# Last two steps of a triangular inverse on 32x32 and 64x64 squares, with other changes around the expert stage, in a one-core decoder layer

### What is the reference?

```python
# gated delta rule, chunks of 64 tokens, 4 heads: the unit lower triangle that is inverted
lmat = jnp.where(strict, jnp.einsum('bhncd,bhnsd->bhncs', k_beta, k) * decay, 0.0)
amat = lmat + jnp.eye(C, dtype=f32)
sol = lax.linalg.triangular_solve(amat, rhs, left_side=True, lower=True, unit_diagonal=True)
...
x = layer_norm(DEEPNORM_ALPHA * x + h, ln2_g[l], ln2_b[l])
# experts
logits = (xt @ router_w + router_b).astype(jnp.float32)
top_val, top_idx = lax.top_k(logits, TOP_K)            # TOP_K = 4 of 32
gate = jax.nn.softmax(top_val, axis=-1)
...
h = clamped_swiglu(xb @ w_gate[e] + b_gate[e], xb @ w_up[e] + b_up[e])
y = h @ w_down[e] + b_down[e]
x = layer_norm(DEEPNORM_ALPHA * x + y_sum, ln3_g[l], ln3_b[l])
```

### What was edited?

It has four parts. The two levels of the inverse are computed on the squares that change alone: M32 and X32 on 32x32 squares, M64 and X64 on 64x64 squares, out of the transposed triangle LT itself, so that the masks and GpSimd's products BT go; results are written negated into X and XT, and the first memory key unit km0 is split round them. The second layer norm of token half 1 is done on VectorE in two fused operations for each half, before and behind the choice of experts, and no longer by ScalarE, GpSimd and VectorE; the gather into expert 0's block waits for that norm only ahead of its second token half. SyncE waits for `order_ready`, set before the block table is made; the counts are made after the first of four steps and not the second; the sums acc2 and acc3 start behind expert 0's gate and up products. In the last block TensorE makes 8 products of the identity ahead of the wait for the second half of gate and up weights, and 11 ahead of the down products.

```diff
@@ -136,13 +122,8 @@
     u += [("dqk0", "A"), ("vtok0", "D"), ("vtok1", "D")]
     u += [("KK0", "D"), ("KK1", "D"), ("KQ0", "D"), ("KQ1", "D"), ("ktok0", "D"), ("ktok1", "D"), ("dqk1", "A")]
     u += [("LT0", "A"), ("LT1", "A"), ("dqk2", "A"), ("dqk3", "A"), ("dv0", "A"), ("dv1", "A")] + [(f"memT{i}", "A") for i in range(4)]
-    for level in range(FIRST_LEVEL, LEVELS):
-        u += [(f"M{level}_0", "A"), (f"M{level}_1", "A")]
-        for g in range(TB):
-            if level < LEVELS - 1:
-                u += [(f"X{level}_{g}", "D")]
-            u += [(f"XT{level}_{g}", "D")]
-        u += LEVEL_FILL[level]
+    u += [("M32", "A"), ("X32", "D"), ("km0", "A"), ("M64", "A"), ("sc0_0", "D"), ("sc0_1", "D"), ("X64", "D")]
+    u += [("km1", "A"), ("sc1_0", "D"), ("sc1_1", "D"), ("aT0", "A")]
     u += [("U0", "A"), ("U1", "A"), ("WT", "A"), ("sc2_0", "D"), ("sc2_1", "D"), ("S", "A"), ("O0", "A"), ("aT1", "A")]
     u += [("WS", "D"), ("sc3_0", "D"), ("sc3_1", "D"), ("km2", "A"), ("aT2", "A"), ("O1", "A")]
     u += [("km3", "A"), ("aT3", "A"), ("vm0", "A"), ("OD0", "A"), ("OD1", "A"), ("vm1", "A")]
@@ -153,14 +134,14 @@
     u += [("oT1", "A"), ("pT3", "A"), ("oT2", "A"), ("oT3", "A"), ("rw", "D")]
     u += [("wo0", "D"), ("wo2", "D"), ("x2T0", "A"), ("wo1", "D"), ("x2T2", "A"), ("x2T1", "A"), ("wo3", "D")]
     u += [("rt0", "D"), ("x2T3", "A"), ("rt1", "D"), ("acc0", "kept"), ("pos", "D"), ("acc1", "kept"), ("xg0", "A")]
-    u += [("acc2", "kept"), ("acc3", "kept"), ("xgT0", "A"), ("cum", "D"), ("etab", "D"), ("GT", "A")]
+    u += [("xgT0", "A"), ("cum", "D"), ("etab", "D"), ("acc2", "kept"), ("acc3", "kept"), ("GT", "A")]
     return u
 
 
 UNITS = unit_table()
 UNIT_AT = {name: i for i, (name, _) in enumerate(UNITS)}
 N_UNITS = len(UNITS)
-LAST_USE = {"xgT0": "pos", "cum": "rt1", "etab": "x2T3", "GT": "etab"}
+LAST_USE = {"xgT0": "pos", "cum": "rt1", "etab": "x2T3", "GT": "etab", "acc2": "wo3", "acc3": "rt0"}
 
 
 def bank_at(name):
@@ -341,6 +320,8 @@
         M, G, pos = (take(64) for _ in range(3))
         assert at[0] <= 704
 
+        LOW_HIGH = [(slice(64 * i, 64 * i + 32), slice(64 * i + 32, 64 * i + 64)) for i in range(2)]
+
         def row_b(v, n, k):
 
             return v.unsqueeze(2).broadcast_to([P, n, k])
@@ -537,7 +517,7 @@
             load_first(D1)
             sp.wait_ge(ln_ready, 5)
             load_role(D1, 1, odd=True)
-            sp.wait_ge(tab_ready, 1)
+            sp.wait_ge(order_ready, 1)
 
             def blocks_through(p, ahead=0):
 
@@ -613,16 +593,6 @@
                 last = pool.tensor_tensor(diag[rows, :, :], ident[rows, rows].unsqueeze(1).broadcast_to([32, PAIRS, 32]),
                                           L[rows, :, rows], ALU.subtract)
             last.then_inc(diag_ready, 1)
-            pool.drain()
-
-            wait_emptied(pool, "LT1")
-            pool.wait_ge(ld_lev, 16)
-            for level in range(FIRST_LEVEL, LEVELS):
-                if level == FIRST_LEVEL:
-                    wait_emptied(pool, "vtok1")
-                else:
-                    pool.wait_ge(unit_filled, UNIT_AT[f"M{level - 1}_1"] + 1)
-                pool.tensor_tensor(BT, LT, tile_b(levT[level], PAIRS, P), ALU.mult).then_inc(bt_ready, 1)
 
 
             def root(i, v):
@@ -643,11 +613,6 @@
 
             root(6, rstd_fin[0])
             root(7, rstd_fin[1])
-            pool.wait_ge(ld_ln, 64)
-            pool.wait_ge(scaled_x, 1)
-            pool.tensor_tensor(x3[:, 1, 0:HALF], x3[:, 1, 0:HALF], ln_g[:, 0:HALF], ALU.mult)
-            pool.drain()
-            pool.tensor_tensor(x3[:, 1, 0:HALF], x3[:, 1, 0:HALF], ln_b[:, 0:HALF], ALU.add).then_inc(ln_ready, 1)
 
             pool.sem_inc(y_copied, 1)
             pool.sem_inc(gselT_ready, 1)
@@ -784,18 +749,18 @@
 
             for i in range(4):
                 empty_T("memT", i, memT)
-            for level in range(FIRST_LEVEL, LEVELS):
-                for g in range(TB):
-                    empty(f"M{level}_{g}", M1[:, 4 * g:4 * g + 4, :], as3(4))
-                if level == FIRST_LEVEL:
-                    empty_km(0)
-                    diff_exp(0, 0)
-                    diff_exp(0, 1)
-                else:
-                    empty_km(1)
-                    empty_aT(0)
-                    diff_exp(1, 0)
-                    diff_exp(1, 1)
+            ps = filled("M32")
+            for low, high in LOW_HIGH:
+                last = act.activation(M1[high, :, low], ps[high, 0:256].rearrange("p (g s) -> p g s", g=PAIRS), ACT.Copy)
+            last.then_inc(act_emptied, 1)
+            empty_km(0)
+            empty("M64", M1[64:128, :, 0:64], lambda ps: ps[64:128, :].rearrange("p (g s) -> p g s", g=PAIRS))
+            diff_exp(0, 0)
+            diff_exp(0, 1)
+            empty_km(1)
+            empty_aT(0)
+            diff_exp(1, 0)
+            diff_exp(1, 1)
             for g in range(TB):
                 empty(f"U{g}", u_sb[:, 4 * g:4 * g + 4, :], as3(4))
             empty("WT", wT, as3(4))
@@ -873,14 +838,10 @@
             ps = filled("x2T3")
             act.activation(x2T[1][:, 4:6, :], ps[:, 0:256].rearrange("p (k t) -> p k t", k=2), ACT.Copy).then_inc(x2T3_first, 1)
             act.activation(x2T[1][:, 6:8, :], ps[:, 256:512].rearrange("p (k t) -> p k t", k=2), ACT.Copy).then_inc(act_emptied, 1)
-            act.wait_ge(offset_in, 1)
-            for h in range(2):
-                part = x3[:, 1, h * HALF:(h + 1) * HALF]
-                act.activation(part, part, ACT.Identity, scale=rstd_fin[1], bias=offset).then_inc(scaled_x, 1)
+            empty("xg0", xg_sb, lambda ps: ps[:, 0:256])
+            empty("xgT0", xgT, lambda ps: ps[:, 0:256].rearrange("p (v h u s) -> p v h u s", v=2, h=2, u=2))
             act.wait_ge(rt_in, 1)
             act.activation(expl, expl, ACT.Exp).then_inc(rt_exp, 1)
-            empty("xg0", xg_sb, lambda ps: ps[:, 0:256])
-            empty("xgT0", xgT, lambda ps: ps[:, 0:256].rearrange("p (v h u s) -> p v h u s", v=2, h=2, u=2))
             empty("GT", gselT, lambda ps: ps[:, 0:256])
 
             def block_copies(n):
@@ -1059,6 +1020,13 @@
             def dv_unit(b):
                 token_major(f"dv{b}", xT, b, lambda k: dv_w[:, k, :], 0)
 
+            def km_part(ps, i, j):
+                w, c = through(7, 8), 2 * i + j
+                for k in range(KC):
+                    last = pe.matmul(ps[:, j * SEQ:(j + 1) * SEQ], w(k)[:, c * P:(c + 1) * P], memT[:, k, :],
+                                     start=(k == 0), stop=(k == KC - 1))
+                return last
+
             def km_unit(i):
                 channel_major(f"km{i}", through(7, 8), (2 * i, 2 * i + 1), memT)
 
@@ -1118,38 +1086,49 @@
             for i in range(4):
                 transpose_block(f"memT{i}", mem3[:, i // 2, :], range(4 * (i % 2), 4 * (i % 2) + 4))
 
+            wait_emptied(pe, "LT1")
             pe.wait_ge(x_init, 1)
-            for level in range(FIRST_LEVEL, LEVELS):
-                pe.wait_ge(bt_ready, level - FIRST_LEVEL + 1)
-                for g in range(TB):
-                    if level > FIRST_LEVEL:
-                        need(f"X{level - 1}_{g}", f"XT{level - 1}_{g}")
-                    per_head(f"M{level}_{g}", lambda o, h: pe.matmul(o, BT[:, 4 * g + h, :], X[:, 4 * g + h, :],
-                                                                   start=True, stop=True))
-                pe.wait_ge(xt_init, 1)
-                for g in range(TB):
-                    need(f"M{level}_{g}")
-                    if level < LEVELS - 1:
-                        per_head(f"X{level}_{g}", lambda o, h: pe.matmul(o, XT[:, 4 * g + h, :], M1[:, 4 * g + h, :],
-                                                                       start=True, stop=True))
-                    per_head(f"XT{level}_{g}", lambda o, h: pe.matmul(o, M1[:, 4 * g + h, :], XT[:, 4 * g + h, :],
-                                                                    start=True, stop=True))
-                if level == FIRST_LEVEL:
-                    need("dqk3")
-                    scores(0)
-                    used_up(1, "dv1")
-                    need("memT3")
-                    arrived(7)
-                    arrived(8)
-                    km_unit(0)
-                else:
-                    scores(1)
-                    km_unit(1)
-                    attention_T(0)
-
-
+            ps = begin("M32")
+            for g in range(PAIRS):
+                for low, high in LOW_HIGH:
+                    last = pe.matmul(ps[high, 32 * g:32 * g + 32], LT[low, g, high], X[low, g, low], start=True, stop=True)
+            last.then_inc(unit_filled, 1)
+            need("memT3")
+            arrived(7)
+            arrived(8)
+            bank_km0 = begin("km0")
+            km_part(bank_km0, 0, 0)
+
+            pe.wait_ge(xt_init, 1)
+            need("M32")
+            ps = begin("X32")
+            for g in range(PAIRS):
+                for low, high in LOW_HIGH:
```

(125 more changed lines are left out.)

### Where does the old version spend its time?

How to read it: one execution, slowest core, us unless ns; L and a number is a source line. 1 busy time by engine, 2 the same in 40 slices (tenths; PEclk the granted TensorE clock), 3 DMA queues, 4 the chain that set the end, 5 groups by cost and what they waited for, 6 DMA issues and landing times.

```text
span 1236.8 us, 19624 instructions
## 1 busy us (share of the span) xinstructions
PE 1081.9 (87%) x7507; PEld 490.9 (40%) x7508; DVE 319.3 (26%) x980; ACT 190.4 (15%) x434; POOL 30.7 (2%) x36
## 2 busy tenths in 40 slices
PE   8999999999898999788887969797979797888884
PEld 6776874965332333223232323232323232222221
DVE  1757423222422222121121212121212121212113
ACT  1231241120211111111111101110101010101111
POOL 0110010100100000000000000000000000000000
PEclk9999999999898999898989989897989898989897
DMA  9733131578599999999999999999999999999995
GB/s 364 274 147 136 69 135 44 205 302 352 207 426 429 429 428 429 428 429 429 429 428 430 428 429 429 428 430 428 429 429 429 428 429 428 429 428 428 429 428 213
DMA packets 44904, 446.58 MB, mean 361 GB/s; under 512 B 6976, under 2 KB 7440, under 8 KB 20176
## 3 DMA queue, kind: packets, MB, share of 16 engines
q1 hardware_dynamic: 40784, 442.43, 85.3%
q10 hardware_dynamic: 4096, 3.82, 1.0%
HBM read 445.19 MB, written 1.05 MB: 361 GB/s over the span
## 4 chain that ended last, share of the span: by engine, by line
PE 51%; DMA 41%; DVE 3%; issue 1%; DVEq 1%; SPq 1%; ACT 0%; ACTq 0%; PEldq 0%
DMA main<-in_exp_w_up_dram 41%; PE bank L1439 17%; PE bank L970 7%; PE bank L960 6%; PE bank L1492 6%; PE bank L1291 2%; PE bank L1210 2%; PE bank L1362 1%; PE bank L1019 1%; PE bank L1476 1%; PE bank L1000 1%; DVEq L1988 1%; DVE kst L1994 1%; DVE main L1991 1%; DVE main L1981 1%
## 5 line engine op out<-in xcount | busy, mean ns | idle before, releaser
L1439 PE MATMUL bank<-main 128*32 128x512 f32 x3008 | 385.3, 666 | 111.5 <-DMA main<-in_exp_w_up_dram 109.7
L1439 PEld LDWEIGHTS bank<-main 128*32 128x32 f32 x3008 | 114.4, 121 | 375.6 <-issue 374.7
L1492 PE MATMUL bank<-main,kst 128*32 128x512 f32 x1504 | 183.2, 606 | 19.3 <-DVE kst L1994 19.3
L1981 DVE TENSOR_TENSOR main<-bank,main 128x256 f32<-128x256 f32 x94 | 39.6, 421 | 577.6 <-PE bank L1476 577.6
L1410 PE MATMUL bank<-main 64*128 64x512 f32 x384 | 95.4, 615 | 0.7 <-ACT main L908 0.7
L888 ACT ACTIVATE main<-bank 128x512 f32<-128x512 f32 x46 | 27.5, 598 | 442.7 <-PE bank L1439 442.3
L970 PE MATMUL bank<-main 128*128 128x512 f32 x192 | 84.0, 593 | 0.3 <-ACT main L758 0.3
L960 PE MATMUL bank<-main 128*128 128x256 f32 x352 | 77.8, 380 | 0.0
L1492 PEld LDWEIGHTS bank<-main,kst 128*32 128x32 f32 x1504 | 39.8, 110 | 95.0 <-issue 66.7
L960 PEld LDWEIGHTS bank<-main 128*128 128x128 f32 x352 | 66.4, 190 | 10.2 <-issue 1.1
L1362 PE MATMUL bank<-main,kst 128*32 128x256 f32 x752 | 52.8, 394 | 4.9 <-DVE kst L1899 4.9
(11 more groups left out here) (300 smaller groups left out, 741.4 us busy)
## 6 DMA issues: line engine op xcount, KB each, us to landing
main<-in_exp_w_gate_dram SPq DMA_DIRECT2D x64, 2048.0 KB, 32.4
main<-in_exp_w_up_dram SPq DMA_DIRECT2D x64, 2048.0 KB, 36.8
main<-in_exp_w_down_dram SPq DMA_DIRECT2D x63, 2048.0 KB, 39.0
main<-in_w_in_dram SPq DMA_DIRECT2D x6, 2048.0 KB, 21.4
main<-in_xa_wk_dram SPq DMA_DIRECT2D x2, 2048.0 KB, 10.3
main<-in_w_out_dram SPq DMA_DIRECT2D x2, 2048.0 KB, 10.7
main<-in_xa_wv_dram SPq DMA_DIRECT2D x2, 2048.0 KB, 10.8
main<-in_xa_wq_dram SPq DMA_DIRECT2D x2, 2048.0 KB, 14.1
```

Of the source, the lines that this page charges most:

```text
L1439: last = pe.matmul(gu_bank[at:at + CAP, :], xg_chunk(k), weights(role, k, f), start=(k == 0), stop=(k == KC - 1))
L1492: last = pe.matmul(y_bank[at:at + CAP, :], hT[:, j, f, :], weights(role, j, h), start=(f == 0 and pair == 0), stop=(f == 1 and pair == 1))
L1981: return tt(dst, gT[:, :, w, :, :], b.unsqueeze(3).broadcast_to([P, 4, 2, CAP]), ALU.add)
```

### How fast was the old version?

| what | value |
|---|---|
| time of the kernel, median of 3 | 1237.11 us |
| profiled execution: its time, its span | 1238.83 us, 1236.8 us |
| busy: PE, DVE, ACT, POOL | 87%, 26%, 15%, 2% of the span |
| moved by DMA | 446.58 MB, mean 361 GB/s |
| 150 to 200 us, 200 to 250 us | PE busy 49.75 and 50.00 us, granted clock 1.00, DMA share 0.30 and 0.33 |
| 320 to 340 us | PE busy 17.32 us, granted clock 0.86, DMA share 0.58, 211 GB/s |
| 340 to 360 us, 400 to 470 us, 470 to 1200 us | 426, 428 and 429 GB/s, DMA share 1.01, 1.00 and 1.01 |
| 1212 to 1218 us | granted clock 0.78, 413 GB/s |
| 1218 to 1220 us, 1220 to 1222 us | granted clock 0.50 in both, 227 and 4 GB/s |

### What was expected?

TensorE was taken to bound the attention stages and DMA, at 428 to 429 GB/s, everything from 340 us. 1237.1 - 5 (inverse) - 6.5 (stream start) - 3.5 (tail) = 1222 us, range 1216 to 1229 us.

### Faster or slower?

Faster: a run takes 1.3% less time than it did.

The changed kernel takes 1222.26 us, the median of 4 runs (1221.63 to 1223.88), beside 1237.24 us for the kernel before (4 runs, 1237.1 to 1241.1), 15.0 us less. The ratio of the two, formed over all runs and not from the two medians, is 0.9873, 95% interval 0.9852 to 0.9895; it stands for 15.7 us. The profiled executions are 1222.16 us (span 1220.3 us) and 1238.83 us (span 1236.8 us), so the traces differ by 16.5 us in span. The profiled execution of the kernel before was one of its longer ones, 1.6 us above the median; the experiment with the identity products alone bears on that.

What follows compares the result with a forecast made beforehand.

Steps and rivals of the forecast that it cites:

- the price of a small product: In the inverse: 0.06 us for a 32-column product and 0.11 us for a 64-column one, 48 and 16 of them.
- the clock: At the stream's start: TensorE's clock, 0.86 in this stretch, decides how much earlier the load comes; no size of its own.
- The inverse: Both levels in attention: 10.4 us of TensorE become 4.6 us of small products plus waits, saving 5 us that later stages pass on.
- The waits: In the inverse: about 0.8 us of waiting behind copies, besides 4.6 us of small products.
- The start of the stream: Router to the third expert's first load: earlier gather, sums and order bring the load about 6.5 us earlier, beside the inverse's gain.
- The gather itself: Into expert 0's block: with the norm off the chain, it starts two to three us earlier.
- the whole table awaited again: SyncE's wait before the load: the order is ready two us before the table.
- The tail: Last down products: 6.21 us at clock 0.50 become about 3.8 us if TensorE is kept busy, and start earlier: 3.5 us.
- The other half of the step: In the tail: the last down products start earlier, but only up to the arrival of the last weights.
- The way to slower: Small products cost 14.3 us, waits eat the stream-start gain, half-clock identity products delay the last block 3 us: 1245 us; slower 0.04.

### Why was the prediction right, and where its terms were off?

The forecast was 1222 us and the kernel takes 1222.26 us. Its main mechanism held: an earlier stream of weights, through a shorter inverse and a shorter way from the router, and a shorter tail. Three of its steps were off: the price of a small product, the size of the gain at the stream's start, where the clock had been given no term, and the tail's price, taken from a single execution.

The main cause: a saturated stream of expert weights starts earlier and ends as much earlier. The third expert's first load was issued at 333.38 us before and at 320.53 us now, 12.85 us earlier (13.8 us counted from TensorE's first long run of products). From that load to the last block's down products it was 884.5 us before and 883.0 to 883.7 us in the changed kernel and in each of six variants, whether the load came at 320 or at 333 us. The rest is the last block's clock.

**The inverse, forecast at 5 us.** The small squares shorten TensorE's way through the inverse by 6.4 us in the trace. With the full 128x128 products put back alone, the third expert's first load came 5.7 us later and the time rose by 4.8 us by the ratios to the kernel before. The step that was off is the price of a small product, forecast at 0.06 us for 32 columns. Measured, 16 of them took 0.69 us and 32 took 0.75 us, 0.02 to 0.04 us each with the last one's own latency in it: the 48 products cost 1.4 us and not 2.9. The estimate for 64 columns, 0.11 us, was low: 8 took 1.07 us, 0.13 each. The waits, forecast at 0.8 us, were about 0.5 us. So the inverse now holds TensorE for some 4.1 us, where the forecast had 5.4 us. A full 128x128 product took 0.22 us (8 in 1.79 us). So the 64x64 squares hold a quarter of the data and cost 60% of a full product, and the 32x32 ones cost under a fifth of one. The 64x64 products of one level all use the same square of the array, one behind the other, where the 32x32 ones alternate between two or more places. The Trainium skill, page "TensorE: Matmul & The Clock Gate", section "The mechanism" of its part 3, says that weight loads overlap with running products only where the row groups differ, and that tiles then run together. The prices point that way, but the trace does not bear the rule out as it stands: in the 64x64 products, all on the same rows, the recorded weight loads cover 1.00 us of the products' 1.14 us. No run here changed the places alone, so the cause of the low price stays open.

**The start of the stream, forecast at 6.5 us.** With norm, gather, sums, counts and table wait put back alone, the load came 8.3 us later in the trace; the ratios give 6.3 us with an interval that holds both. By the trace the term was too small. The forecast named the clock, as a mean of 0.86 over 320 to 340 us, and gave it no term; that mean hid a stretch at half clock. TensorE had idled from 318 to 320 us, and its granted clock was 0.50 from 320 to 324 us. In the changed kernel it waited at most 0.9 us, and the clock was 1.00 from 310 to 320 us. The gather itself starts 3.0 us earlier, counted from the end of the router's products (3.2 us behind it now, 6.2 us before), as the forecast had it with two to three. The parts: with the whole table awaited again the load came 2.6 us later (the forecast said two); with the two sums ahead again at full clock, 1.3 us. The other 4.4 us are left to the norm taken off the gather's way, the counts one step earlier, and the clock; these were not undone one by one. What the clock does in this place two kernels show: with the whole of this part put back, TensorE idled 2.87 us ahead of the gather, its clock fell to 0.50 and the two sums took 3.78 us; with the sums alone put back it stayed at 1.00 and they took 1.98 us.

**The tail, forecast at 3.5 us.** In the two traces it is 3.7 us: 1.1 us between the load and the last block's down products, and 2.6 us in these (6.21 to 3.64 us). Alone in the kernel before, the identity products brought 2.7 us at the median; taken out of the changed kernel alone, they cost 2.0 us by the ratios, 1.5 us in the trace and 0.6 us by the medians, each against its own kernel before. The step that failed is that the forecast took the 6.21 us of one trace for what every execution pays: that execution took 1.6 us more than the median, and without the identity products the changed kernel needed 5.33 us for the same products. The forecast also put all of the 6.21 us at a granted clock of 0.50; it was 0.50 to 1222 us and 0.71 from 1222 to 1224 us. The other half of the step, that the down products would be held up by the last weights, did not come about: DMA moved only 102 GB/s from 1206 to 1208 us, and the 32 down records ran in 3.64 us without a break.

**The sum.** The terms were 5, 6.5 and 3.5 us; by the traces they are 5.7, 8.3 and 3.7, less 1.0 us of a later start-up that is no part of the change, which makes 16.7 us beside the traces' 16.5. By the ratios they are 4.8, 6.3 and 2.0 to 2.8 us, 13.1 to 13.9 us, where the whole is 15.7 us. By plain differences of medians, each against the kernel before in its own set of runs, they are 4.1, 6.0 and 0.6 to 2.7 us, 10.7 to 12.8 us, where the whole is 15.0 us. Each is uncertain by 2 to 3 us, so these sums neither confirm nor contradict that of the traces. That the forecast met the median to 0.3 us is partly luck: its terms stood between the readings by the trace and by the ratios.

**The way to slower, 1245 us,** asked for small products that cost as much as full ones and for identity products at half clock. Neither was so: the 11 identity products took 2.62 us and ended ahead of the down products' operands.

### What carries over to other kernels?

Where a saturated transfer stream fills most of the time, find the instruction that issues its first unhindered transfer and shorten the way to it; in the traces here each microsecond came back at the end, with four different shortenings (the inverse, the whole of the stream's start, the table wait alone and the sums alone). A wait that seems hidden can cost twice, by itself and by the clock at which the work behind it runs. Products that fill a known wait ahead of the last short stretch are cheap, and in the kernel before, over 15 and 11 runs, they also made the time steadier. One trace's price for a stretch at half clock is not what every execution pays.

### What did the runs show of the hardware that was not expected?

- Small float32 products on several 32x32 squares of the array cost far less than their column count let expect: 32 of 32 columns in 0.75 us, against 8 full ones of 128 columns in 1.79 us, with the same number of columns in all. Eight of 64x64, with half the columns, took 1.07 us.
- The same local history did not give the same clock. After 2.16 and 2.17 us of waiting for weights, behind the same products in the last block, 32 records took 3.64 us in one kernel (the changed one without identity products) and 5.34 us in another (the kernel before). The Trainium skill, page "TensorE: Matmul & The Clock Gate", section "HAM oscillation — how this bites in real kernels", describes waits for DMA between short stretches of products that bring the clock down each time. The traces agree with the fall itself (5.34 us against 3.64 us), and show also that a wait of one length need not bring it.
- The spread of the time, 4.0 us over 15 runs of the kernel before, fell to 1.3 us over 11 runs of it with 19 identity products in the last block.
